# A two-layer hybrid mixer: spacing the MLP weight conversions and moving the modulation's half blocks

## The diff under test

The conversions leave the place ahead of the loop; one goes out in each of the steps 2, 4, ..., 32, in both layers. Half block n is loaded in step n instead of n - 1, and its product and sum are done in step n + 2 instead of n + 1.

```diff
 # TensorE
-                if l == 0 and 1 <= n <= NHALF:
-                    ada_half(n - 1)
+                if l == 0 and 2 <= n <= NHALF + 1:
+                    ada_half(n - 2)
 # VectorE
-                if l == 0 and 1 <= n <= NHALF:
-                    ada_half(n - 1)
-                if l == 0 and n == NHALF + 1:
+                if l == 0 and 2 <= n <= NHALF + 1:
+                    ada_half(n - 2)
+                if l == 0 and n == NHALF + 2:
                     e.wait_ge(*v_ada.at('half', NHALF - 1))
 # GpSimd, ahead of the loop
                 e.wait_ge(*pe_ada.at('mm', NADA - 1))
-                ada_half(0)
-                ada_half(1)
-            mlp_weights(l, range(4))
 # GpSimd, in the loop
-                if n % 5 == 0 and n < NF:
-                    mlp_weights(l, range(4 + n // 5 * 2, 6 + n // 5 * 2))
+                if n % 2 == 0 and 2 <= n <= 2 * NU:
+                    mlp_weights(l, [n // 2 - 1])
...
-                if l == 0 and n >= 1 and n + 1 < NHALF:
-                    e.wait_ge(*pe_ada.at('half', n - 1))
-                    ada_half(n + 1)
+                if l == 0 and 0 <= n < NHALF:
+                    if n >= 2:
+                        e.wait_ge(*pe_ada.at('half', n - 2))
+                    ada_half(n)
```

## The program it belongs to

```python
for l in range(DEPTH):                                  # 2
    mod_lat = (silu(c) @ ada_w[l] + ada_b[l])[:, None, :]   # 1024 x 6144
    sh1, sc1, g1, sh2, sc2, g2 = jnp.split(mod_lat, 6, axis=-1)
    h = modulate(rmsnorm(x, norm1_g[l]), sh1, sc1)
    y, _ = token_mixers(h @ w_in[l], ...)     # RG-LRU, linear attention, mLSTM
    x = x + g1 * (y @ w_out[l])
    h = modulate(rmsnorm(x, norm2_g[l]), sh2, sc2)
    x = x + g2 * (jnp.square(jax.nn.relu(h @ mlp_w1[l])) @ mlp_w2[l])
    # the context goes through the same, but for the last layer
return rmsnorm(x, final_g)
```

## Baseline

| what | value |
|---|---|
| median of 3 runs | 2545.88 us (2543.07 to 2794.55) |
| profiled execution, its own time | 2545.11 us |
| span of its slowest core | 2543.5 us (cores: 2519.1 to 2543.5) |
| TensorE busy (matmul) | 2037.3 us, 80% |
| VectorE, ScalarE busy | 1100.0 us, 1101.0 us (43% each) |
| GpSimd busy | 465.1 us, 18% |
| TensorE in the chain that ended last | 66% |
| DMA in the same chain | 4% |

### Profiler output for the unedited kernel

The page is one execution under the profiler, slowest core; times in us unless marked ns, Lnnn a source line. Parts: engine busy times, 40 slices in busy tenths (PEclk is TensorE's granted clock), DMA queues, the critical chain, the costliest instruction groups (busy, mean ns, idle before and its releaser), DMA issues.

```text
span 2543.5 us, 44412 instructions; the slowest of 8 cores (2519.1 to 2543.5 us)
## 1 busy us (share of the span) xinstructions
PE 2037.3 (80%) x15198; PEld 1197.7 (47%) x15198; DVE 1100.0 (43%) x1864; ACT 1101.0 (43%) x2148; POOL 465.1 (18%) x521
## 2 busy tenths in 40 slices
PE   4257598876755999999998779977773699999996
PEld 3133255543423556666654345554341366665543
DVE  5244365445554422432431466644555442352342
ACT  1355376655553312522520377765554430341231
POOL 0111123445441000000001001344544000000000
PEclk8578699887856999999999799988885899999998
DMA  8999889754133222432442964542413222234352
GB/s 201 226 141 113 102 93 105 104 84 71 32 94 104 83 84 83 150 133 83 142 115 74 133 90 51 74 80 42 73 44 110 91 100 84 83 128 138 105 177 83
DMA packets 201481, 261.15 MB, mean 103 GB/s; under 512 B 68080, under 2 KB 158768, under 8 KB 188976
## 3 DMA queue, kind: packets, MB, share of 16 engines
q0 software_dynamic: 155312, 87.25, 28.3%
q1 hardware_dynamic: 36592, 143.79, 17.2%
q10 hardware_dynamic: 9360, 27.26, 2.9%
HBM read 299.91 MB, written 70.25 MB: 146 GB/s over the span
## 4 chain that ended last, share of the span: by engine, by line
PE 66%; issue 8%; ACT 8%; DVE 6%; POOL 5%; DMA 4%; another core or an unknown queue 1%; DVEq 0%; ACTq 0%; POOLq 0%; SPq 0%
PE psum L533 42%; PE psum L933 18%; ACT BUF L1403 2%; DMA AW<-ada_w 1%; ACT GRS L1403 1%; DMA LXS<-xc 1%; PE psum L724 1%; POOL LE L1943 1%; DMA ST<-x 1%; DVE MT L950 1%; POOL LE L1949 1%; ACT H L1403 1%; PE psum L732 1%; DVE GPL L961 1%
## 5 line engine op out<-in xcount | busy, mean ns | idle before, releaser
L533 PE MATMUL psum<-H,RING 128*128 128x384 bf16 (+2 forms) x2816 | 481.4, 334 | 21.8 <-ACT H L1403 21.8
L533 PEld LDWEIGHTS psum<-H,RING 128*128 128x128 bf16 x2816 | 277.4, 99 | 221.2 <-issue 29.3
L933 PE MATMUL psum<-A1Y,RING 128*128 128x384 bf16 (+2 forms) x2112 | 359.3, 331 | 6.2 <-DVE XT L958 6.2
L1403 ACT ACTIVATE TM<-psum 128x384 f32<-128x384 f32 (+2 forms) x352 | 175.5, 500 | 299.9 <-PE psum L533 165.9
L958 DVE SCALAR_TENSOR_TENSOR XT<-psum,MOD,XT 128x384 f32<-128x384 f32 (+2 forms) x176 | 104.3, 626 | 463.9 <-PE psum L933 403.4
L933 PEld LDWEIGHTS psum<-A1Y,RING 128*128 128x128 bf16 x2112 | 206.2, 98 | 156.7 <-issue 11.5
L950 DVE TENSOR_TENSOR A1Y<-TM 128x384 bf16<-128x384 f32 (+2 forms) x264 | 149.5, 570 | 191.4 <-ACT TM L1403 191.1
L950 DVE TENSOR_TENSOR GSC<-psum,CB 128x1024 bf16<-128x1024 f32 x108 | 131.5, 1218 | 100.6 <-PE psum L704 63.5
L1403 ACT ACTIVATE H<-XT 128x384 bf16<-128x384 f32 (+2 forms) x88 | 42.4, 525 | 268.8 <-DVE XT L958 268.8
L533 PE MATMUL psum<-BUF,WO 128*128 128x384 bf16 (+2 forms) x704 | 122.9, 337 | 12.7 <-DVE BUF L958 12.7
L933 PE MATMUL psum<-A1X,RING 128*128 128x384 bf16 (+2 forms) x704 | 121.7, 331 | 0.0
(11 more groups left out here) (226 smaller groups left out, 3405.4 us busy)
## 6 DMA issues: line engine op xcount, KB each, us to landing
RING<-w1s SPq DMA_DIRECT2D x48, 1024.0 KB, 4.9
RING<-w2s SPq DMA_DIRECT2D x48, 1024.0 KB, 5.0
w1s<-mlp_w POOLq DMA_DIRECT2D x16, 1024.0 KB, 60.6
w2s<-mlp_w POOLq DMA_DIRECT2D x16, 1024.0 KB, 14.1
XT<-xs ACTq DMA_DIRECT2D x5, 3072.0 KB, 13.8
AW<-ada_w POOLq DMA_DIRECT2D x12, 1024.0 KB, 28.2
AH<-ada_w POOLq DMA_DIRECT2D x24, 512.0 KB, 11.0
xs<-XT ACTq DMA_DIRECT2D x3, 3072.0 KB, 13.2
```

Source lines behind the costliest of these rows:

```text
L533: inst = e.matmul(out, lhsT=lhsT, rhs=rhs, start=(i == 0), stop=(i == len(pairs) - 1))
L933: inst = e.matmul(ps(b * 512, n), lhsT=v3(RING[i % NR], 256)[:, f % 16, kt * 128:(kt + 1) * 128], rhs=a1t(l, f, t0 - p0, n), start=(f == 0 ...
L1403: return e.activation(out=out, in_=in_, func=func, **kw)
```

## Measured

The kernel now needs 0.96% less time.

| | before | after |
|---|---|---|
| median | 2543.42 us (5 runs) | 2521.43 us (5 runs) |
| ratio, 95% interval | | 0.9904, 0.9887 to 0.9921 |
| profiled execution, span of its slowest core | 2543.5 us | 2519.8 us |
| mean span of the 8 cores | 2531.2 us | 2506.1 us |
| TensorE's wait on AH, mean of the cores | 35.0 us | 0.3 us |

Faster by 0.96%, within the 2% that the forecast called most likely, and inside its range. A few runs of both kernels in which one die ran at a lower clock are left out of every ratio here.

The account below looks back on a forecast made before the run. The prediction took TensorE in layer one's attention to be held by a transfer, a half block of layer two's modulation. Its sum was 2545.9 - 34.7 + 7.3 = 2518.5 us; it predicted 2518 us, between 2500 and 2542.

Parts of the forecast that it names:

- the 2% that the forecast called most likely: For the whole kernel's time, a change within 2% either way, given a chance of 0.90.
- The wait goes away whole: Layer one's attention, third half block: one conversion (14.1 us) plus half block (11.0 us), 25.1 us, fits two 14 us steps.
- The wait lies on the path, with all of its 34.7 us: Layer one's attention: ScalarE and VectorE stand with TensorE during its DMA wait, so removing it gains 34.7 us.
- After the stall the clock is granted whole from 320 to 400 us: Layer one, after the stall: if idle time bought the full clock, losing it costs 10% of 73.3 us busy, about 7 us.
- I expect no wait before the MLP: End of the attention loop: conversions ending at step 32, not 25, cause no wait, as DMA engines are nearly free there.

## Looking back

### Why the prediction was right, and where its steps missed

The main cause of the 0.96% is the one that was forecast. Six conversions of MLP weights stood ahead of a half block on GpSimd's queue, and TensorE waited 35.0 us for it on the mean of the cores; with the conversions one in two steps it waits 0.3 us. With the conversions alone spaced the kernel took 2520.48 us against 2547.84 before; with the half blocks alone moved it took 2544.42 us and stood 35.6 us for its first half block. The spacing is the whole of the measured effect; the later use of the half blocks may be worth a few microseconds on the mean of the cores, which the times don't resolve.

In what follows the lead is the time by which the changed kernel is ahead of the kernel before at the same instruction of ScalarE, as the mean of the eight cores.

**"The wait goes away whole", as one conversion (14.1 us) and the half block (11.0 us) fit into two steps of 14 us.** Right in its outcome, by luck in its sizes. In the changed kernel the time from the third half block's issue to its use, two steps, is 16.1 us on every core, not 28, and 25.1 us of transfers wouldn't have fitted. But the conversion ahead of it had landed (at 208 to 222 us) before it was issued (at 230 to 237 us), and it took only 5.4 to 9.1 us. The slowest core's longest half block, 19.8 us, was used 0.1 us after it had landed: at that place no slack is left.

**The wait lies on the path, with all of its 34.7 us.** Right, and the term was a little small: the lead grows by 37.9 us across the stall, from 1.0 to 38.9. The trace before shows where the rest comes from. TensorE's granted clock is at 0.50 (1.2 of 2.4 GHz) from 248 to 286 us on core 6, the stall and 7 us beyond it, and the same eight matmuls take 1.90 us ahead of the stall and 3.62 us behind it, both in the kernel before:

```profile
236.70 1.90 PE L533 MATMUL psum<-BUF,WB0k 128*128 128x512 bf16 x8
278.95 0.57 PE L533 MATMUL psum<-CCb,AH 128*128 128x2 bf16 x16 [34.66 <-DMA AH<-ada_w]
280.88 3.62 PE L533 MATMUL psum<-BUF,WB0k 128*128 128x512 bf16 x8
```

**After the stall the clock is granted whole from 320 to 400 us; if the idle time bought that, its loss costs about 7 us.** This step failed. Over the same work, the granted clock is 1.00 with the stall and 0.99 in the changed kernel, and it takes 80.0 and 81.8 us. With the conversions alone spaced there is no stall either, and the clock is 1.00 and the time 80.0 us. From just behind the stall on (285 to 409 us before) it is 0.97 in both kernels, and the stretch takes 123.6 us before and 125.6 after: 2.0 us, not 7.3. The stall bought no clock; it cost some. The Trainium skill has the same sign in TensorE: Matmul & The Clock Gate, Part 1, The HAM clock gate: "the default state is throttled, and activity releases the throttle." By that rule, the trace agrees: 0.50 in and just behind the idle stretch.

**The conversions end at step 32 in place of 25, and "I expect no wait before the MLP".** This failed as well. Conversions as late as step 32 lie beside the loads of the recurrence's inputs, which GpSimd copies for TensorE; TensorE's wait on that copy rose by 2.7 us in layer one (7.1 to 9.8) and 2.5 in layer two (6.2 to 8.7), and the lead fell by 3.1 and 4.1 us there. With the conversions ended at step 26 the first of these losses is 0.1 us and the second 0.5. These loads are issued by SyncE and the conversions by GpSimd, so the two do not stand in one queue; that they meet in the DMA engines is the reading left. On core 6 the longest such load at the end of layer one took 8.6 us to land, issued while the last conversion was under way (684 to 704 us), against 5.1 us in the kernel before. The Trainium skill says this of transfers that scalar, sync and gpsimd start (DMA: Bandwidth & Descriptors, Issuing engines are not separate DMA queues): they run on the same 16 DMA engines and interleave. The trace agrees in that GpSimd's longest wait for such an input at the end of layer one grows from 5.4 to 8.8 us on core 6.

**What the prediction didn't name.** The conversion of step 14 stands ahead of the recurrence's gate weights, which are used in the step in which they are loaded. The lead falls by 5.8 us there: 3.0 us more wait (4.7 to 7.7), and a lower clock in that stretch (0.892 against 0.922, 61.7 us against 55.9). With that one conversion behind the gate weights the wait is 3.1 us, the stretch takes 55.8 us at a clock of 0.927, and the loss is gone.

So the sum came near by two errors that offset each other: the gain was 4.2 us larger than the forecast's term (38.9 against 34.7), and what is given back is 13.7 us (38.9 less 25.2 at the end), not 7.3. Of that, 13.0 lie in three places in which TensorE waits longer, directly or through GpSimd's copy, for a transfer that has a conversion ahead of it or beside it, and none of them was the forecast's. With the conversions kept out of those places, and out of pairs beside half blocks, the kernel took 2512.9 us against 2522.69 for the changed one on the same chip, some 10 us less on the slowest core and 5 to 7 us on the mean of the cores; the ratios to the kernel before are 0.986 (0.9839 to 0.9882) and 0.9904 (0.9882 to 0.9926), intervals that just touch. Still open is what layer two gives back in that kernel, 6.3 us.

### What to carry to other kernels

A long background transfer costs by what stands behind it on its queue: put it behind, not ahead of, a load that is used within a step, and spread it over the stage at the rate at which the stage leaves the queue free (here one conversion, a median of 10 to 18 us, in two steps; pairs brought 18.5 us of waits back). Before a transfer is moved, list the loads that are used soonest in every step it moves to, on other queues as well, and read the length of the steps at that place from the trace: the mean over the stage (14 us) was nearly twice the 8 us steps in which it mattered. And compare two traces by the same instruction's time, not by windows of time: the lead by work shows at once where a gain is made and where it is given back.

### What the runs showed of the hardware

- On core 6 the granted clock fell to 0.50 some 4 us into the stall and stayed there for 7 us after it; the idle time was not repaid by more clock later (1.00 with the stall and 1.00 without it, over the work of 320 to 400 us, where only the conversions were spaced). A wait of TensorE thus cost somewhat more than its length: 37.9 us of lead for 35.0 us of wait.
- A copy of 64 KB issued behind a 1 MB conversion and a half block landed in a median of 15.4 us on core 6, behind the half block alone in 6.2 us (10.0 to 15.4 and 6.2 to 10.3 us over the cores). In the kernel before, with no conversion just ahead either, it took 5.5 to 6.3 us on four cores and 11.1 to 13.9 us on the other four; why is not shown.
- The eight cores gain very unequally (8.7 to 44.6 us at the end, with the same wait of 34 to 37 us removed on each), and the unequal part shifts from run to run of the same kernel: core 0 gained 37.0 us in one profiled execution and 26.6 in the other, core 6 23.7 and 38.1. The mean of the cores (25.2 and 23.2 us) repeats better than most single cores.
